# The first weight slot in four quarters, each queued behind a pair of input tiles

**Trace summary.** How to read it: one execution, slowest core, us unless ns; L and a number is a source line. 1 busy time by engine, 2 the same in 40 slices (tenths; PEclk the granted TensorE clock), 3 DMA queues, 4 the chain that set the end, 5 groups by cost and what they waited for, 6 DMA issues and landing times.

```text
span 1708.3 us, 21445 instructions
## 1 busy us (share of the span) xinstructions
PE 1687.0 (99%) x8588; PEld 1401.2 (82%) x8588; DVE 1065.2 (62%) x1779; ACT 723.3 (42%) x1155; POOL 154.8 (9%) x144
## 2 busy tenths in 40 slices
PE   8999999999999999999999999999999999999997
PEld 8877777888888888888888888889888888888886
DVE  7355557766665347745769665657554769667565
ACT  5436664322222237476423222535566533332533
POOL 2100000000000000111100000011211100000012
PEclk9999999999999999999999999999999999999998
DMA  4331012555554321221222222221322122222221
GB/s 178 116 112 50 26 50 87 201 196 194 197 197 160 111 99 75 99 84 65 75 99 92 97 90 94 96 99 50 124 99 75 49 99 99 97 91 90 93 99 50
DMA packets 31138, 177.49 MB, mean 104 GB/s; under 512 B 3677, under 2 KB 5869, under 8 KB 13886
## 3 DMA queue, kind: packets, MB, share of 16 engines
q1 hardware_dynamic: 22048, 144.71, 23.6%
q0 software_dynamic: 8608, 31.21, 5.3%
q10 hardware_dynamic: 382, 0.19, 0.0%
HBM read 171.28 MB, written 4.78 MB: 103 GB/s over the span
## 4 chain that ended last, share of the span: by engine, by line
PE 96%; DVE 2%; DMA 1%; ACT 1%; issue 0%; ACTq 0%; DVEq 0%
PE ps L640 29%; PE ps L642 29%; PE ps L641 28%; PE ps L1264 1%; PE ps L1252 1%; PE ps L875 1%; PE ps L905 1%; PE ps L838 1%; DVE h L1905 1%; PE ps L1099 1%; PE ps L897 1%; PE ps L678 1%; PE ps L870 0%; PE ps L836 0%; DMA w_raw<-in_w 0%; PE ps L849 0%
## 5 line engine op out<-in xcount | busy, mean ns | idle before, releaser
L640 PE MATMUL ps<-Xh,w_hi 128*128 128x512 f32 (+2 forms) x1760 | 667.0, 379 | 4.7 <-DVE y L1905 2.1
L642 PE MATMUL ps<-Xh,w_lo 128*128 128x512 f32 (+2 forms) x1760 | 655.7, 373 | 0.0
L641 PE MATMUL ps<-Xl,w_hi 128*128 128x512 f32 (+2 forms) x1760 | 655.6, 373 | 0.0
L1905 DVE TENSOR_TENSOR w_lo<-w_raw,w_hi 128x2048 fp32r<-128x2048 f32 (+1 forms) x161 | 312.2, 1940 | 252.1 <-ACT w_hi L1344 251.8
L640 PEld LDWEIGHTS ps<-Xh,w_hi 128*128 128x128 f32 x1760 | 331.8, 189 | 68.9 <-issue 10.8
L1344 ACT ACTIVATE w_hi<-w_raw 128x2048 fp32r<-128x2048 f32 (+1 forms) x158 | 260.5, 1652 | 294.1 <-DMA w_raw<-in_w 271.2
L641 PEld LDWEIGHTS ps<-Xl,w_hi 128*128 128x128 f32 x1760 | 332.0, 189 | 59.1 <-issue 2.6
L642 PEld LDWEIGHTS ps<-Xh,w_lo 128*128 128x128 f32 x1760 | 331.6, 188 | 57.9
L1912 DVE SCALAR_TENSOR_TENSOR cacc<-ain,vec,cacc 128x512 f32<-128x512 f32 x240 | 166.4, 764 | 0.0
L1344 ACT ACTIVATE gt<-ps 128x512 f32<-128x512 f32 x48 | 28.6, 596 | 200.7 <-PE ps L642 200.6
L640 PE MATMUL ps<-act_h,w_hi 128*128 128x512 f32 (+1 forms) x192 | 71.5, 373 | 1.7 <-DVE act_l L1905 1.7
(11 more groups left out here) (322 smaller groups left out, 2165.1 us busy)
## 6 DMA issues: line engine op xcount, KB each, us to landing
w_raw<-in_w SPq DMA_DIRECT2D x134, 1024.0 KB, 4.8
ada_w<-in_w_ada POOLq DMA_DIRECT2D x48, 512.0 KB, 4.7
bias_scratch<-brow POOLq DMA_DIRECT2D x2, 1312.0 KB, 6.6
h<-in_xT SPq DMA_DIRECT2D x4, 512.0 KB, 5.9
out<-h SPq DMA_DIRECT2D x8, 256.0 KB, 2.1
bias<-bias_scratch POOLq DMA_DIRECT2D x1, 1024.0 KB, 9.3
bias<-bias_scratch POOLq DMA_DIRECT2D x1, 512.0 KB, 7.4
cact<-in_c POOLq DMA_DIRECT2D x1, 512.0 KB, 6.5
```

The lines of the kernel that those rows point to most:

```text
L640: nc.tensor.matmul(o_, whi, xhi, start=start, stop=False)
L641: nc.tensor.matmul(o_, whi, xlo, start=False, stop=False)
L642: return nc.tensor.matmul(o_, wlo, xhi, start=False, stop=stop)
L1905: return nc.vector.tensor_tensor(o_, a_, b_, op)
```

**Old kernel.**

| | us |
|---|---|
| timed runs, median of 3 | 1711.81 |
| timed runs, lowest to highest | 1707.98 to 1712.76 |
| profiled execution, span (its only time on record) | 1708.3 |
| TensorE busy, share of the span | 1687.0, 99% |
| TensorE matmuls of L640, L641 and L642, share of the chain that ended last | 29%, 28%, 29% |
| first weight matmul of the first slot starts | 19.20 |

**Reference program.**

```python
h = jnp.concatenate([meta, x], axis=1)          # 16 meta tokens, 512 tokens
hn = rms_norm(h, ln_pre_mix[layer])             # x * rsqrt(mean(x^2) + eps) * gain
proj = jnp.einsum('bld,dc->blc', hn, w_in[layer])
```

**Patch.** The slot's transfer is cut into four; each quarter is issued behind one input transfer and has a semaphore of its own. ScalarE rounds the first three quarters between the squares of the first norm (after tiles 3, 5 and 6) and the fourth after the root. VectorE makes three rests ahead of the first scaled tile and the fourth within the loop over tiles. GpSimd waits for the last weight quarter instead of the last input transfer before it issues the constants. The counts that later slots of the same buffer wait for are one transfer lower.

```diff
+        w0_in = [sem(f"w0_in{i}") for i in range(4)]
...
             for i in range(4):
+                quarter = slice(i * SLOT // 4, (i + 1) * SLOT // 4)
                 sp.dma_start(h[:, 2 * i:2 * i + 2, :], a["xT"][:, 2 * i:2 * i + 2, :]).then_inc(x_in[i], 16)
+                sp.dma_start(w_raw[:, 0, quarter], a["w"][0, :, quarter]).then_inc(w0_in[i], 16)
...
-            for g in range(N_SLOTS):
+            for g in range(1, N_SLOTS):
...
-            pool.wait_ge(x_in[3], 16)
+            pool.wait_ge(w0_in[3], 16)
...
-                sc.wait_ge(w_landed[g % NBUF], 16 * (g // NBUF + 1))
+                if g:
+                    sc.wait_ge(w_landed[g % NBUF], 16 * (g // NBUF + (1 if g % NBUF else 0)))
+                else:
+                    sc.wait_ge(w0_in[part], 16)
...
                 square(h[:, j, :], j, j)
+                if j in (3, 5, 6):
+                    slot_hi(0, (3, 5, 6).index(j))
...
-            slot_hi(0, 0)
             token_root(0, B_ST)
-            for part in range(1, 4):
-                slot_hi(0, part)
+            slot_hi(0, 3)
...
             token_roots(0)
-            for part in range(2):
+            for part in range(3):
                 slot_lo(0, part)
...
-                if 1 <= j < 3:
-                    slot_lo(0, j + 1)
+                if j == 1:
+                    slot_lo(0, 3)
```

**Predicted.** TensorE was taken to bound the kernel from about 24 us, so the first weight matmul's start counts: 1.85 us later less 0.25 regained gives 1.6 us on 1711.81, that is 1713.4 us, range 1708.5 to 1717.0.

**After the run.** Run time stayed within half a per cent, up by 0.23%.

The changed kernel takes 1713.94 us (median of 11 runs, 1712.17 to 1716.12) against 1709.53 us of the kernel before in the same runs (1707.98 to 1712.76). The ratio is 1.0023, with a 95% interval of 1.0016 to 1.0031: 4.4 us slower, between 2.7 and 5.3 us.

The account below looks back on a forecast made before the run.

Parts of the forecast that it names:

- the price of the weight bytes: First norm: three quarters of the slot ahead of the last pair delay its landing 1.7 us, to about 11.5 us.
- The split between the seventh and the eighth square: First norm, ScalarE: a split quarter placed between these squares adds its full 0.63 us before the token sums.
- The start of the token sums: First norm, TensorE: the token sums start near 14.1 to 14.2 us instead of 12.31, 1.85 us later.
- What the change takes out: Start and tile loop: removed work was largely hidden; TensorE regains 0.25 us of 0.32 us idle in the loop.
- The way to a clearly slower kernel: TensorE's wait before the sums grows to some 4.6 us, half clock reaches first weight matmuls: 1718 us; chance 0.11.

**Why the prediction was right in its direction and its range, and where it missed.**

**The main cause.** The kernel is slower because the last pair of input tiles, which the first norm waits for, lands 3.7 us later (13.29 us instead of 9.57) behind three quarters of a weight slot. With the four input transfers put first again, and the slot still cut in four, the kernel took 1709.89 us, 0.9993 of before (0.9985 to 1.0002): the whole loss was gone. With the changed transfers kept, and only ScalarE's splits and VectorE's rests of the slot put back in their old places, it took 1713.74 us and the loss stayed.

**The step that failed: the price of the weight bytes.** The prediction took 1 MB of the kernel before to need 2.2 us, charged the last pair with three quarters of it, 1.7 us, and had it land at about 11.5 us. It landed at 13.29, so the term is 3.7 us, more than twice the forecast. A small part is a reading: the 2.2 us ran from GpSimd's release (9.86 us), which came 0.3 us after the pair had landed, to ScalarE's first split (12.08 us); from landing to landing the slot took 2.5 us, which makes the three quarters 1.9. With the three quarters in one piece ahead of the last pair, ScalarE got that pair at 11.67 us, 2.1 us later than before. The larger part is that the change sends these bytes as 2 KB out of every row, between the pairs, and there the rate didn't hold: from 4 to 6 us the changed kernel moved 184 GB/s, before 402. With quarters of the same size made of whole 8 KB rows ScalarE got the pair at 12.16 us, so some 1.2 us of the miss belong to the cut into 2 KB of every row and 0.5 to the alternating, from one execution each; landings with the same transfers ahead of them differed by 0.3 us between two executions. Why the cut costs this isn't shown. It isn't that 2 KB pieces are always slow: from 10 to 12 us the changed kernel, still alternating, moved 406 GB/s, and with the inputs first the same quarters, one behind the other, moved 278 GB/s where they began (8 to 10 us) and 395 from 10 to 12 us. The Trainium skill, "DMA: Bandwidth & Descriptors", section "Rules for kernel authors", advises 128 partitions and at least 1 MiB in a transfer for the most bandwidth. The traces agree in part: between 4 and 10 us the slot in one transfer behind the inputs went with 360 to 420 GB/s and the 256 KB quarters between the pairs with 184 to 347; but the quarters reached 406 later, and quarters on 32 partitions, with 361 to 364 GB/s, did better than those on 128.

**The split between the seventh and the eighth square** was charged in full, 0.63 us. It cost 0.2: with the splits put back, the sums started 2.20 us after ScalarE got the pair (13.35 to 15.55), in the changed kernel 2.45 (13.31 to 15.76). Without the split, the eighth square only waits for VectorE, whose adds take 0.7 us each.

**The start of the token sums** was forecast 1.85 us later and came 3.45 us later, at 15.76 us instead of 12.31. That is less than 3.7 and 0.2 together, because the kernel before didn't wait for the last pair: its sums waited for VectorE's adds, one behind the other from 7.58 us on, and started 2.7 us after the landing, where 2.2 are enough.

**What the change takes out** was said to be hidden, but for an idle time of TensorE in the tile loop, 0.25 us of at most 0.32. That was the right place and too small: from the first weight matmul to the transposes behind the slot it takes 17.8 us instead of 18.4, about 0.5 us given back. Where TensorE waits for VectorE in that loop, its matmuls start 0.43 to 0.45 us apart instead of 0.12; the kernel before has two such breaks in its first 4 us, the changed kernel one, so a break alone is worth 0.3 us. The net lag in the trace is 3.0 us, against the 1.6 forecast.

**The time.** 1713.94 us against 1713.4 forecast: that it is so close is luck, as two misses cancel. The forecast added 1.6 us to a median of three runs, 1711.81; over eleven runs the median of before is 1709.53, and the measured difference is 4.4 us, with an interval of 2.7 to 5.3. The 3.0 us of the trace lie inside. What fills the rest isn't settled. One candidate is the clock of the sums: TensorE's granted clock was 0.50 during the sums of the kernel before as profiled, and they took 1.87 us; with the inputs first again, after a wait of like length (2.69 against 2.77 us), they ran at full clock in 1.05 us. In the changed kernel and in all three others where weights go ahead of the last pair, the wait was 4.3 us or more and the sums took 1.86 to 1.87. An execution of before that starts the sums at full clock gains 0.8 us which those four didn't show; how often it does was not measured. Another candidate is the half clock further on: near 655 us all profiles have such a stretch but that of before, near 280 us three of the six, and between the two profiles compared these make 2 us. One execution of each kernel can't say how often they come.

**The way to a clearly slower kernel** was that half clock would reach into the first weight matmuls. In the changed kernel it didn't: the granted clock is 1.00 from 22 to 24 us, and the weight matmuls after the start at 22.66 us follow each other in the same 0.12 us as before. The execution profiled with the splits put back came closer: its clock was still 0.50 from 20 to 22 us, and the first weight matmul started at 22.45.

**What to carry to other kernels.**

A transfer put ahead of the one that the start waits for delays it by what its bytes cost (2.1 us for 0.75 MB here), and cut into quarters between the pairs it cost 1.6 us more. Before splitting a transfer to get its first part sooner, look whether anybody waits for that part. Here nobody did (in the kernel before, the slot was split in the shadow of the sums and the spread), so an earlier quarter had nothing to win. The kernel that the traces point to, with the inputs first and the changed order of the rests, was not run. Price a cut transfer by a row that shows transfers of that shape, at that place in the queue, not by the rate of the large one. And take a landing from the transfer's own time to landing: an engine that it releases showed it 0.3 us late.

**What was not expected of the hardware.**

- With transfers of 256 KB, 2 KB out of each of 128 rows, between transfers of 512 KB, the 16 DMA engines were busy for only 0.72 of the time from 4 to 6 us and moved 184 GB/s, although SyncE had issued three pairs and three quarters, 2.25 MB, by 4.0 us and less than 1 MB had been moved by 6 us; with the splits put back it was the same, 0.74 and 186. What held them isn't shown. Quarters of 8 KB rows gave 0.99 and 364. The same 2 KB transfers ran at 395 to 406 GB/s from 10 to 12 us.
- Two executions with nearly the same wait of TensorE before the sums (2.77 and 2.69 us) were granted half and full clock for them. Likewise the half clock near 280 and 655 us came in some of the six profiles, each of another kernel, and not in others, and moved a profiled span by some 2 us in a program of 1710 us. A difference of a few microseconds is read from anchors in the trace (a landing, a first matmul) rather than from two spans.
